# A two-layer decoder step on one core: the state product moved between gate tiles, token squares summed from the token rows, the first expert's rows selected with the selection stationary

## The edit

- `state_product` for both halves runs in the gate stage, after the projection of tile 13 and before `head_squares`, into other PSUM banks; ScalarE copies and stores it there, from a buffer in the ring. The weight load into that buffer's slot waits for the store. In the first-expert stage nothing waits for this store any more.
- The squares of the 8 hw tiles and their mean-square products on TensorE are gone. ScalarE squares the token rows out of PSUM and sums them (`accum_out`), in two halves; the standard deviation is then there per token, without a transpose.
- The first expert's rows are taken with `gsel` as the stationary operand: 6 products of 512 columns in place of 24 of 96. The gain is multiplied on the rows by VectorE, 8 transposes follow, and the split is one copy and one subtraction for each half in place of four and four.
- The split buffers are granted to ScalarE before the selection, and the normed rows are computed at other places in VectorE's order.

```diff
--- before.py
+++ after.py
@@ -244,6 +244,8 @@
             for j in range(4):
                 add((("ho", j), 4 + j))
         if t == 13:
+            for j in range(2):
+                add((("hs", j), 2 + j))
             add((("hvar", 0), 4))
     for h in range(HH):
         add((("hrs", h), 4 + (h + 1) % 4))
@@ -252,14 +254,12 @@
         add((("hw", i), i % 3))
         if i == 0:
             add((("lg", 0), 7))
-            add((("ms", 3), 3))
         if i in (0, 4):
             for t in range(3):
                 add((("tok", t, i // 4), 4 + t))
     add((("lgt", 0), 7))
-    add((("mst", 0), 3))
-    add((("hs", 0), 2))
-    add((("hs", 1), 0))
+    add((("first", 0), 3))
+    add((("first", 1), 2))
     add((("rk", 0), 1))
     count = [0] * 8
     out = {}
@@ -396,6 +396,7 @@
         cross = part(arena, 12544, 8, P)
         itmp = part(arena, 13568, 2, NT)
         lev = [part(ring, scratch + 2048 * j, 2048) for j in range(2)]
+        hs_out = part(ring, scratch, 8, P)
 
         hunit = [part(ring, a, NS, P) for a in (scratch + 4096, scratch + 5120, spare)]
         kd_tok = part(ring, scratch + 6144, 16, P)
...
@@ -768,6 +774,7 @@
                     sp.wait_ge(x_scattered, 96)
                     load_rows(2)
                 if t < RING and MOE_SLOT[t] == HI_SLOT + 1:
+                    sp.wait_ge(hs_store, 16)
                     filled(sp, ("lv", 7, 3))
                 elif t < RING and MOE_SLOT[t] == HI_SLOT + 2:
                     filled(sp, ("hs", 1))
@@ -1099,34 +1106,46 @@
                         freed(act, ("ho", 2 * j))
                         freed(act, ("ho", 2 * j + 1))
                         A.activation(osq[:, 4 * j:4 * j + 4, :], oH[:, 4 * j:4 * j + 4, :], ACT.Square).then_inc(sq_ok, 1)
+                if t == 13:
+                    for j in range(2):
+                        filled(act, ("hs", j))
+                        frees(A.copy(hs_out[:, 4 * j:4 * j + 4, :], bank(("hs", j)).rearrange("p (a t) -> p a t", a=4)),
+                              ("hs", j))
+                    freed(act, ("hs", 0))
+                    freed(act, ("hs", 1))
+                    act.dma_start(hg_pout, hs_out).then_inc(hs_store, 16)
             filled(act, ("hvar", 0))
             frees(A.activation(std[0:8, :], bank(("hvar", 0), 8)[:, 0:NT], ACT.Sqrt, bias=eps_n[0:8]), ("hvar", 0))
             for h in range(HH):
                 freed(act, ("hrs", h))
                 A.copy(oH_hi[:, h, :], oH[:, h, :]).then_inc(o_hi_ok, 1)
-            def x_rows(q):
+            def x_squares(q):
 
                 for t in range(3):
                     m = P if t < 2 else NS
                     filled(act, ("tok", t, q))
+                    A.activation(arena[0:m, 2112 + 512 * t:2624 + 512 * t], bank(("tok", t, q), m), ACT.Square,
+                                 accum_out=sq_tok[0:m, q, t:t + 1]).then_inc(sq_tok_ok, 1)
+
+            def x_rows(q):
+
+                for t in range(3):
+                    m = P if t < 2 else NS
                     frees(A.copy(x_tok[0:m, t, 512 * q:512 * q + 512], bank(("tok", t, q), m)), ("tok", t, q))
 
             for i in range(8):
                 ahead(("hw", i))
-                freed(act, ("hw", i))
-                A.activation(hsq[:, i, :], xT[:, i, :], ACT.Square).then_inc(squares, 1)
-                if i == 5:
-                    x_rows(0)
-            filled(act, ("ms", 3))
-            frees(A.activation(std_row, bank(("ms", 3), 1)[:, 0:NT], ACT.Sqrt, bias=eps_n[0:1]), ("ms", 3))
+            x_squares(0)
+            x_rows(0)
+            act.wait_ge(sq_tok_ok, 3)
+            x_squares(1)
+            act.wait_ge(sq_tok_ok, 6)
+            act.wait_ge(sq_bias_ok, 1)
+            for t in range(3):
+                m = P if t < 2 else NS
+                A.activation(std_tok[0:m, t:t + 1], sq_tok[0:m, 1, t:t + 1], ACT.Sqrt, bias=sq_bias[0:m, t:t + 1],
+                             scale=1.0 / D).then_inc(std_tok_ok, 1)
             x_rows(1)
-            for j in range(2):
-                filled(act, ("hs", j))
-                frees(A.copy(hs_out[:, 4 * j:4 * j + 4, :], bank(("hs", j)).rearrange("p (a t) -> p a t", a=4)),
-                      ("hs", j))
-            freed(act, ("hs", 0))
-            freed(act, ("hs", 1))
-            act.dma_start(hg_pout, hs_out).then_inc(hs_store, 16)
             act.wait_ge(route_ok, 1)
             rounds = act.value_load(nri[0:1, 0:1], min_val=1, max_val=ROUNDS)
             act.sem_inc(y_store, 16)
@@ -1596,7 +1615,16 @@
             V.memset(lg, 0.0)
             V.memset(mm_, 0.0)
             V.memset(rstd_tok, 1.0)
-            residual("hw")
+            for i in range(8):
+                filled(dve, ("hw", i))
+                frees(V.tensor_tensor(xT[:, i, :], xT[:, i, :], bank(("hw", i))[:, 0:NT], ALU.add), ("hw", i))
+                ahead(("hw", i))
+                if i == 6:
+                    dve.wait_ge(sq_tok_ok, 3)
+                    V.tensor_scalar(sq_bias[:, 0:2], sq_tok[:, 0, 0:2], 1.0 / D, NEPS, ALU.mult, ALU.add)
+                    V.tensor_scalar(sq_bias[0:NS, 2:3], sq_tok[0:NS, 0, 2:3], 1.0 / D, NEPS, ALU.mult, ALU.add)\
+                        .then_inc(sq_bias_ok, 1)
+            freed(dve, ("hw", 7))
             filled(dve, ("lg", 0))
             frees(V.tensor_copy(lg_row, bank(("lg", 0), 8)[:, 0:NT]), ("lg", 0))
             filled(dve, ("lgt", 0))
@@ -1616,14 +1644,23 @@
             link(i)
             V.tensor_tensor(mm_[:, 0:2, :], oab[:, 0, 0:2, :], oab[:, 1, 0:2, :], ALU.add)
             V.tensor_tensor(mm_[0:NS, 2, :], oab[0:NS, 0, 2, :], oab[0:NS, 1, 2, :], ALU.add).then_inc(mask_ok, 1)
-            filled(dve, ("mst", 0))
-            V.reciprocal(rstd_tok[:, 0:2], bank(("mst", 0))[:, 0:2])
-            frees(V.reciprocal(rstd_tok[0:NS, 2:3], bank(("mst", 0), NS)[:, 2:3]), ("mst", 0))
+            dve.wait_ge(std_tok_ok, 3)
+            V.reciprocal(rstd_tok[:, 0:2], std_tok[:, 0:2])
+            link(V.reciprocal(rstd_tok[0:NS, 2:3], std_tok[0:NS, 2:3]))
+
+            def normed_rows(t):
+
+                m = P if t < 2 else NS
+                freed(dve, ("tok", t, 1))
+                V.scalar_tensor_tensor(out=h_tok[0:m, t, :], in0=x_tok[0:m, t, :], scalar=rstd_tok[0:m, t:t + 1],
+                                       in1=g_row[0:m, :], op0=ALU.mult, op1=ALU.mult).then_inc(h_tok_ok, 1)
+
+            dve.wait_ge(rows_in, 32)
+            normed_rows(0)
             V.tensor_scalar(rowf, ixf[:, :, 0:2].rearrange("p t w -> p w t"), float(C), float(C), ALU.mult, ALU.add)
             filled(dve, ("rk", 0))
             frees(V.tensor_copy(rk, bank(("rk", 0))[:, 0:32].rearrange("p (a e) -> p a e", a=4)), ("rk", 0))
             freed(dve, ("rk", 0))
-            freed(dve, ("mst", 0))
             dve.wait_ge(mask_ok, 1)
             V.scalar_tensor_tensor(out=reff, in0=rk[:, 0:3, 0], scalar=1.0, in1=mm_[:, :, 0], op0=ALU.add, op1=ALU.mult)
             V.tensor_tensor(r1, rk[:, 0:3, :].unsqueeze(1).to_broadcast([P, 2, 3, 8]), oab, ALU.mult)
@@ -1644,26 +1681,19 @@
             link(V.scalar_tensor_tensor(out=vt, in0=va, scalar=float(2 * C), in1=vt, op0=ALU.is_ge, op1=ALU.add))
             V.scalar_tensor_tensor(out=rowi, in0=vt, scalar=float((NE - 1) * C), in1=rowf, op0=ALU.mult, op1=ALU.add)\
                 .then_inc(rows_ok, 1)
-            dve.wait_ge(rows_in, 32)
-            filled(dve, ("hs", 1))
-            for t in range(3):
-                m = P if t < 2 else NS
-                freed(dve, ("tok", t, 1))
-                V.scalar_tensor_tensor(out=h_tok[0:m, t, :], in0=x_tok[0:m, t, :], scalar=rstd_tok[0:m, t:t + 1],
-                                       in1=g_row[0:m, :], op0=ALU.mult, op1=ALU.mult).then_inc(h_tok_ok, 1)
-            dve.wait_ge(hs_store, 16)
+            normed_rows(1)
+            normed_rows(2)
+
+            for q in range(2):
+                z = slice(512 * q, 512 * q + 512)
+                filled(dve, ("first", q))
+                frees(V.tensor_tensor(first_rows[0:C, z], bank(("first", q), C), g_row[0:C, z], ALU.mult), ("first", q))
             for z in range(2):
                 dve.wait_ge(xg_full, z + 1)
-                for k in range(4):
-                    i = V.tensor_scalar(xe_hi[:, 4 * z + k, :], bank_t(1 - z)[:, k, :],
-                                        vec[:, GAIN3 + 4 * z + k:GAIN3 + 4 * z + k + 1], None, ALU.mult)
-                i.then_inc(xe_hi_ok, 1)
+                V.tensor_copy(xe_hi[:, 4 * z:4 * z + 4, :], bank_t(1 - z)).then_inc(xe_hi_ok, 1)
                 dve.wait_ge(xe_hi_ok, z + 1)
-                for k in range(4):
-                    i = V.scalar_tensor_tensor(out=xe_lo[:, 4 * z + k, :], in0=bank_t(1 - z)[:, k, :],
-                                               scalar=vec[:, GAIN3 + 4 * z + k:GAIN3 + 4 * z + k + 1],
-                                               in1=xe_hi[:, 4 * z + k, :].bitcast(F32), op0=ALU.mult, op1=ALU.subtract)
```

(82 more changed lines are left out.)

## What the kernel has to compute

```python
def hgrn_mixer(h, w_in, lb, norm_g, w_out, s0):
    ...
    o, s = hgrn_scan(q, k, logf, i, s0.astype(F32))
    on = o * lax.rsqrt(jnp.mean(o * o, axis=-1, keepdims=True) + NORM_EPS) * norm_g.astype(F32).reshape(HG_HEADS, HG_DV)
    o = (jax.nn.silu(g.astype(F32)) * on.reshape(bsz, l, HG_HEADS * HG_DV)).astype(h.dtype)
    return o @ w_out, s

def rmsnorm(x, g, eps=NORM_EPS):
    xf = x.astype(F32)
    y = xf * lax.rsqrt(jnp.mean(xf * xf, axis=-1, keepdims=True) + eps)
    return (y * g.astype(F32)).astype(x.dtype)

def moe_swiglu(h, router, wg, wu, wd):
    probs = jax.nn.softmax((h @ router).astype(F32), axis=-1)
    vals, idx = lax.top_k(probs, TOP_K)
    ...
    for e in range(N_EXPERTS):
        out = out + combine[..., e:e + 1] * swiglu(h, wg[e], wu[e], wd[e]).astype(F32)
```

## Where the time went without the edit

| what | value |
|---|---|
| time, median of 3 runs | 1814.52 us (1813.11 to 1817.56) |
| profiled execution: its own time, span | 1817.31 us, 1815.5 us |
| PE, PE weight load, DVE, ACT busy, share of the span | 94%, 75%, 72%, 61% |
| chain that ended last: PE line of the expert and dense products (L1740) | 27% |
| DMA | 514.12 MB, mean 283 GB/s |

### One profiled run, no edit

One profiled execution on the slowest core, in us unless ns is written; L12 is line 12 of the kernel. 1 busy time (PEld: TensorE's weight loads), 2 busy tenths in 40 slices (PEclk: granted clock), 3 DMA queues, 4 the chain that ended last, 5 costly groups with the idle time before them and its releaser, 6 DMA issues.

```text
span 1815.5 us, 24718 instructions
## 1 busy us (share of the span) xinstructions
PE 1708.8 (94%) x9761; PEld 1362.5 (75%) x9761; DVE 1303.7 (72%) x1200; ACT 1101.4 (61%) x1059; POOL 77.2 (4%) x102
## 2 busy tenths in 40 slices
PE   6999988899998989878999999999999999999993
PEld 6888868799998988666777777777777777777772
DVE  5566555555546974428888888888888888888885
ACT  4444533544345555225777777787777777877773
POOL 1022220000000010010000000000000000000001
PEclk9999999899999989878999999999999999999997
DMA  8578887455463542348999999999999999999962
GB/s 313 192 260 288 298 306 263 136 175 177 142 230 103 172 145 82 140 162 347 365 361 391 368 371 378 364 387 364 360 389 368 370 380 356 386 370 365 391 231 80
DMA packets 165924, 514.12 MB, mean 283 GB/s; under 512 B 5753, under 2 KB 57153, under 8 KB 158561
## 3 DMA queue, kind: packets, MB, share of 16 engines
q1 hardware_dynamic: 146144, 446.85, 66.5%
q0 software_dynamic: 15696, 57.84, 9.1%
q10 hardware_dynamic: 4016, 8.49, 1.3%
HBM read 472.30 MB, written 40.86 MB: 283 GB/s over the span
## 4 chain that ended last, share of the span: by engine, by line
issue 56%; PE 28%; DVE 7%; ACT 2%; DMA 2%; POOL 1%; POOLq 0%; DVEq 0%; ACTq 0%
PE ps L1740 27%; ACT ring_low_parts L926 1%; DVE ring L1320 1%; PE ps L1881 1%; DVE ring_low_parts L1269 1%; DVE ring L1528 1%; DMA ring<-in_state_retention 1%; DMA ring<-in_state_hgrn 1%; DVE ring L1497 0%; DVE arena L1514 0%; DVE ring L1496 0%; DMA ring<-y_scr,expert_arena 0%; POOL y_scr L860 0%; DVE arena L1448 0%; DVE ring L1469 0%
## 5 line engine op out<-in xcount | busy, mean ns | idle before, releaser
L1685 DVE TENSOR_TENSOR ring_low_parts<-ring,expert_weights_high 128x2048 fp32r<-128x2048 f32 x336 | 761.7, 2289 | 133.8 <-ACT expert_weights_high L1140 132.6
L1140 ACT CAST expert_weights_high<-ring 128x2048 fp32r<-128x2048 f32 x336 | 639.6, 1914 | 211.0 <-PE ps L1740 201.1
L1740 PE MATMUL ps<-expert_weights_high,expert_x_parts 128*96 128x512 f32 x1792 | 453.6, 395 | 14.0 <-DVE expert_x_parts L1663 14.0
L1740 PEld LDWEIGHTS ps<-expert_weights_high,expert_x_parts 128*96 128x96 f32 x1792 | 288.6, 162 | 136.5 <-issue 14.2
L1269 DVE TENSOR_TENSOR ring_low_parts<-ring,ring_low_parts 128x1024 fp32r<-128x1024 f32 (+2 forms) x180 | 207.4, 1164 | 168.3 <-ACT ring_low_parts L926 167.1
L1740 PE MATMUL ps<-normed_high,ring_low_parts 128*128 128x264 f32 x1344 | 269.3, 292 | 10.8 <-DVE normed_low L1263 9.8
L926 ACT CAST ring_low_parts<-ring 128x1024 fp32r<-128x1024 f32 (+2 forms) x180 | 179.7, 999 | 153.5 <-PE ps L1740 153.5
L1740 PE MATMUL ps<-ring_low_parts,expert_x_parts 128*96 128x512 f32 x896 | 244.0, 394 | 0.0
L1740 PEld LDWEIGHTS ps<-normed_high,ring_low_parts 128*128 128x128 f32 x1344 | 218.6, 192 | 13.9 <-issue 10.9
L1740 PE MATMUL ps<-expert_weights_high,hide_parts 128*96 128x512 f32 x896 | 226.2, 394 | 0.0
L1740 PEld LDWEIGHTS ps<-ring_low_parts,expert_x_parts 128*96 128x96 f32 x896 | 144.6, 161 | 63.3
(11 more groups left out here) (249 smaller groups left out, 1306.7 us busy)
## 6 DMA issues: line engine op xcount, KB each, us to landing
ring<-in_moe_w_gate SPq DMA_DIRECT2D x56, 2048.0 KB, 7.8
ring<-in_moe_w_up SPq DMA_DIRECT2D x56, 2048.0 KB, 8.5
ring<-in_moe_w_down SPq DMA_DIRECT2D x56, 2048.0 KB, 7.5
ring<-in_ret_w_in SPq DMA_DIRECT2D x8, 2048.0 KB, 12.4
ring<-in_state_retention POOLq DMA_DIRECT2D x32, 512.0 KB, 7.9
out_ret_s<-ring POOLq DMA_DIRECT2D x32, 512.0 KB, 5.0
ring<-in_hg_w_in SPq DMA_DIRECT2D x8, 2048.0 KB, 8.0
ring<-in_ffn_w_gate SPq DMA_DIRECT2D x11, 1024.0 KB, 5.5
```

Of the source, the lines that this page charges most:

```text
L1140: A.copy(half_hi(g), half_raw(g)).then_inc(w_hi_ok, 1)
L1685: V.tensor_tensor(half_lo(g), half_raw(g), half_hi(g).bitcast(F32), ALU.subtract)\
L1740: return nc.tensor.matmul(out, lhsT, rhs, start=first, stop=last)
```

## A guess before measuring

The prediction took TensorE to pace the expert loop, so an earlier expert 0 comes off the end one for one. Its terms, 11.5 + 3 + 4 + 1 - 4 = 15.5 us off, gave 1799 us, range 1793 to 1806.

## Timing with the edit

Run time went down by 1.2%.

The changed kernel takes 1795.69 us (median of 4 runs, 1793.26 to 1796.76) against 1814.88 us before (4 runs, 1813.11 to 1817.56). The ratio is 0.9884, with a 95% interval of 0.9866 to 0.9903: 21 us less by the ratio (0.0116 x 1814.88), 19.2 us by the two medians. The profiled executions have spans of 1815.5 and 1793.2 us, 22.3 us apart.

A forecast was written before the change was run, and what follows sets the result against it.

The forecast's parts named there:

- the moved store and the earlier loads: Gate stage: the store moved there and the weight loads issued earlier should collide with nothing; no time was charged.
- The expert loop passes the start on one for one: Expert loop: paced by TensorE, busy 200 of 200 us, so an earlier expert 0 shortens the end equally.
- The rival: Expert loop: DMA engines set the pace, plus 4 us in gate stage and 2.5 from copies: 1821 us; slower 0.03.
- The selection and what follows it: Selection start to expert 0: 26.1 us becomes 14.5, products about 10 at clock 0.50 plus 4.5 behind; 11.5 saved.
- The squares, forecast as 5 us: Hw tiles: eight mean-square products of about 0.5 us go, 4 us; token copies hold TensorE up about 1 less.
- The state product in the gate stage: Gate stage: whole state product, twice 2.05 us, added where TensorE has hardly a gap: plus 4 us; copies should fit.
- The second half of the state product out of the way of the selection: Ahead of the selection: without this half there, the selection starts about 3 us earlier.

## Review

### Why the prediction came out as it did

The prediction was 1799 us with a range of 1793 to 1806; measured were 1795.69 us, inside it. The gain was forecast as 15.5 us and is 19.2 us by the medians, 21 us by the ratio and 22.3 us between the two profiles. The mechanism and the direction held; two terms were sized too small, and a part of the larger one is the clock, which was luck.

- **The main cause** of the measured outcome is that expert 0 no longer waits for the store of the prompt's state. Before, VectorE stood 19.01 us for it, and TensorE started expert 0 only 13.97 us after the end of the selection; now it is 2.97 us. Taking only this wait out of the kernel before, by another buffer for the store, brings 12.5 us (ratio 0.9931); putting the state product and its store back into the changed kernel costs 13.4 us.
- **Why the wait was so long.** The store took 22.0 us to land, as four weight pieces of 2 MB were issued from 0.7 us ahead of it on, by the same event, the end of the state product. With those loads held until the store had landed it took 3.2 us, and the kernel before was 12.9 us faster by that one line. The prediction read the wait but not its cause; it did not need to, since the change takes the wait away whatever its cause. It also said that the moved store and the earlier loads collide with nothing: the store lands in 3.2 us in the gate stage.
- **The expert loop passes the start on one for one.** This was forecast from TensorE's 200 busy us of 200 and from ScalarE's waits for TensorE. From the start of expert 0 to the last group of expert products lie 963.17 us before and 963.57 us after, and 962.8 to 964.2 us in six more kernels, while the starts lie between 801.02 and 823.57. The rival, that a DMA share of 0.98 is the true pace, is refuted.
- **The selection and what follows it, forecast as 14.5 us from its start to expert 0: too much.** It is 10.8 us, so 15.3 us are saved of 26.1 and not 11.5. The step that missed is the clock. The prediction took 0.50 from the window of 801 to 812 us and expected no better; over the old selection as a whole, 797.43 to 809.60, the clock was 0.60, and over the new one it was 0.74. The products took 7.83 us and not 10. The gain, transposes and split took 2.97 us and not 4.5. The product of duration and clock is the same in three traces of the new selection, 7.83 x 0.74 = 5.8, 6.36 x 0.92 = 5.9 and 10.30 x 0.56 = 5.8 us, and 7.1 to 7.6 us in five of the old form (14.20 x 0.50 = 7.1, 12.17 x 0.60 = 7.3 and 11.12 x 0.68 = 7.6 among them). So the price was too low for the clock that was assumed: at 0.50 the products would have taken 5.8 / 0.50 = 11.6 us, by this estimate, and the kernel about 3.8 us more, near the forecast of 1799 us. That it came out below is the better clock. The prediction did not foresee it, and no run explains it.
- At an equal clock the new form is worth about a fifth of the products' time, and 1 to 2 us from the start of the selection to expert 0, by an estimate from the same numbers. Going back to the old form costs 5.3 us, by these traces most of it because that kernel was granted a lower clock, from before its selection on.
- **The squares, forecast as 5 us (4 for the eight mean-square products and 1 for a shorter wait): too small.** The stretch from the first to the last logits product of the hw tiles is 6.50 us shorter. The mean-square product was priced by its 0.5 us. Taking it away shortened a tile from 4.69 to 3.94 us, 0.75 us, since TensorE also lost time around it. From the transposes of a tile to the next weight product it was 770.81 - 769.80 = 1.01 us with the mean-square product between them, and 770.15 - 769.85 = 0.30 us without. The wait for ScalarE's token copies stretched one tile to 6.32 us, 1.6 us more than the others. Going back to the old squares costs 7.6 us, more than the 6.50, as the selection behind them then ran at 0.56 and not at 0.74.
- **The state product in the gate stage, forecast as +4 us:** 3.73 us of products, and everything behind it 3.6 us later, by the means of four traces each. The rival's further 2.5 us, from copies that hold up the tiles, did not come. But the prediction's reason, that TensorE has hardly a gap there, misreads the stage: from 720 to 740 us before, TensorE was busy 14.82 us of 20. The product cost its full time because it stands ahead of the gaps. In all eight traces TensorE still waits 5.18 us for the heads' reciprocal RMS behind it. By an estimate from these two numbers the product would fit into that wait; no run tried it.
- The second half of the state product out of the way of the selection was forecast as 3 us: from the last logits product to the selection 11.06 us before and 8.07 after, 2.99 us less, and 3.15 us less with the state product moved alone.
- The parts do not add: undone one by one they cost 13.4, 5.3 and 7.6 us, 26.3 in all, more than the whole change brings. With the store late the selection is done at 794.8 us and VectorE stands until 811.28, so what the new selection gains is lost in the wait.
- What stays open: moving the state product alone brings 9.6 us to the kernel before, and leaving it in place but taking only its wait away 12.5 us, or holding the weight loads 12.9 us. Whether the new squares and selection with one of these two would beat the change was not run.

### What to carry to other kernels

When a wait for a small transfer is long, look at what was issued to the DMA engines by the same event; ordering the small one first can be worth as much as removing the wait (12.9 against 12.5 us here), for one line. Work whose result only goes out to memory does not become free by being moved: the state product cost 3.6 us at its new place and gave 3 us back at its old one, and the gain lay in the wait. Price a small matmul in a stream of others by the pitch of the stream with and without it, not by its own row. Price a short stretch of products at both levels of the clock, and check the assumed clock over the whole stretch and not over a part of it.

### What the hardware showed unexpectedly

- A store of 512 KB in packets of 0.5 KB took 22.0, 21.9 and 21.9 us in three kernels in which 8 MB of weight loads were issued with it, and 3.2 us in five in which they were not. The 384 KB store beside it took 11.5 us in the kernel before and 3.1 us with the state product moved alone.
- DMA queues that had work at the same time moved nearly equal numbers of packets, whatever the packets held: 504, 504 and 511 in 10 us of the kernel before, for 2.00, 1.87 and 0.26 MB, and 349, 355 and 357 from 799 to 806 us in the kernel with the state product late.
- The same 6 products of the new selection took 6.36, 7.83 and 10.30 us, as they were granted a clock of 0.92, 0.74 and 0.56. With the state product in front of it, TensorE had been busy 5.38 of 5.40 us, and the new selection was granted 0.92; without it, and with the old squares, TensorE had been busy 2.45 of 3.95 us, and the same selection was granted 0.56. Windows of these two kernels, the stretch ahead and the selection, first with the state product late:

```profile
783.00:788.40 5.40, 5.38 (x35) 5.28 (x35) 2.62 (x18) 1.84 (x4) 0.00 (x0) 0.79 0.00 2
788.41:794.80 6.39, 6.36 (x13) 1.78 (x12) 3.67 (x3) 4.35 (x4) 1.82 (x2) 0.92 0.78 278
```

and with the old squares:

```profile
792.40:796.35 3.95, 2.45 (x19) 2.29 (x19) 2.85 (x14) 0.00 (x0) 0.00 (x0) 0.85 1.02 413
796.35:806.60 10.25, 10.25 (x13) 2.57 (x13) 3.92 (x11) 7.79 (x5) 5.09 (x6) 0.56 0.73 275
```

  That the idle time ahead set the clock is not shown: no run changed it alone, and one pair speaks against it. The changed kernel was busy 2.97 of 4.50 us ahead of its selection and was granted 0.74 in it; with the old selection, TensorE had been busy more of the time, 4.30 of 5.80 us, and was granted 0.50.
